# Delta rule: vector lengths by a product with a matrix of ones over 512 moving columns, square root and reciprocal on the full-width rows, and a new order of the parts

## The edit

The squares of a head's keys, meta keys and queries become the moving operand (512, 16 and 512 columns) of three products whose weight is a 128 by 128 matrix of ones, so that each sum stands at once on all partitions, in the banks `nk`, `nm` and `nq`. ScalarE takes the square roots from those banks into a tile of 128 x 2 x 528. VectorE takes the reciprocals there in place, 528 columns for keys and 512 for queries, at the start of `UNIT_K` and `UNIT_Q`, and multiplies with them. The nine one-column products, the nine turns (`SCALES`), the bank `ss` and the small VectorE part `LENGTHS` are gone. Beside that the parts stand in another order on TensorE and VectorE: the meta head's decays (`DECAYS_M`, `ARG_M`) come first instead of last, `DECAYS_F` follows behind them, the meta rounds stand about half a round later, the last subtraction of a finished head (`tail3`) is a part of its own, and in the scan `UNIT_K` stands ahead of `state2`, `UNIT_Q` ahead of `state3`, and `CONV_2.3` ahead of `scan4`. The parts of the first head are reordered too, and ScalarE does `LENGTHS` ahead of `SPLIT_V` there.

```diff
--- before.py
+++ after.py
@@ -1080,7 +1080,7 @@
         k_tok = sbuf(nc, ctx, "dn_k_tok", [P, NC5, DK])
-        inv_len = sbuf(nc, ctx, "dn_inverse_lengths", [P, 2 * NC5])
+        length = sbuf(nc, ctx, "dn_lengths", [P, 2, TOK])
         gz = sbuf(nc, ctx, "dn_gate_z", [P, SEQ])
@@ -1117,8 +1117,8 @@
-        early = Banks(core, [("q", 2), ("pm0", 3), ("k", 3), ("pm1", 5), ("v", 5), ("pm2", 2), ("bf", 6),
-                             ("bb", 6), ("bm", 6), ("nq", 2), ("ss", 3), ("nk", 3), ("nm", 5), ("z", 6), ("kk", 5), ("kkm", 5)], DH)
+        early = Banks(core, [("q", 2), ("pm0", 3), ("k", 3), ("pm1", 5), ("v", 5), ("pm2", 2), ("bm", 6),
+                             ("bf", 6), ("bb", 6), ("nq", 2), ("nk", 3), ("nm", 5), ("z", 6), ("kk", 5), ("kkm", 5)], DH)
         order = [("qk", 7), ("tk", 0), ("tv", 0), ("tm", 0)]
@@ -1140,22 +1140,22 @@
         pe_levels = ("turn0 PROJ_Q.0 first1 meta_keys PROJ_Q.1 second1 PROJ_Q.2 PROJ_Q.3 "
-                     "turn1 meta_turn0 DECAYS_F PROJ_Q.4 first2 PROJ_Q.5 second2 meta_first1 PROJ_Q.6 PROJ_Q.7 "
-                     "turn2 tail PROJ_K.0 first3 meta_second1 PROJ_K.1 PROJ_K.2 second3 meta_turn1 PROJ_K.3 "
-                     "turn3 meta_first2 PROJ_K.4 DECAYS_B first4 meta_second2 PROJ_K.5 token_k second4 meta_turn2 PROJ_K.6 "
-                     "PROJ_K.7 turn4 meta_first3 DECAYS_M PROJ_V.0 first5 meta_second3 PROJ_V.1 PROJ_V.2 second5 token_v "
+                     "turn1 meta_turn0 DECAYS_M PROJ_Q.4 first2 PROJ_Q.5 DECAYS_F second2 meta_first1 PROJ_Q.6 PROJ_Q.7 "
+                     "turn2 tail PROJ_K.0 first3 meta_second1 PROJ_K.1 PROJ_K.2 second3 PROJ_K.3 meta_turn1 "
+                     "turn3 PROJ_K.4 DECAYS_B first4 meta_first2 PROJ_K.5 token_k second4 meta_second2 PROJ_K.6 "
+                     "PROJ_K.7 turn4 meta_turn2 PROJ_V.0 PROJ_V.1 first5 meta_first3 PROJ_V.2 second5 meta_second3 token_v "
                      "PROJ_V.3 turn5 PROJ_V.4 PROJ_V.5 first6 token_m PROJ_V.6 second6 PROJ_V.7").split()
-        pe_scan = ("values0 PROJ_Z0 update0 PROJ_Z1 SUMS state1 values1 PROJ_Z2 update1 PROJ_Z3 state2 SCALES values2 PROJ_Z4 "
+        pe_scan = ("values0 PROJ_Z0 update0 PROJ_Z1 SUMS state1 values1 PROJ_Z2 update1 PROJ_Z3 state2 values2 PROJ_Z4 "
                    "update2 state3 PROJ_Z5 values3 update3 state4 values4 KEYS QUERIES update4 PROJ_Z6 PROJ_Z7").split()
...
         act_scan = "scan0 SPLIT_V LENGTHS scan1 scan2 scan3 scan4".split()
-        dve_levels = ("turn0 conv_v first1 scores meta second1 tail0 turn1 tail1 first2 meta_turn0 second2 "
-                      "turn2 meta_first1 CONV_0.1 first3 ARG_F meta_second1 second3 tail2 meta_turn1 "
-                      "turn3 CONV_0.2 meta_first2 first4 CONV_0.3 meta_second2 second4 CONV_0.4 meta_turn2 "
-                      "turn4 ARG_B CONV_1.1 meta_first3 first5 CONV_1.2 meta_second3 second5 CONV_1.3 turn5 ARG_M CONV_1.4 "
-                      "first6 second6").split()
-        dve_scan = ("scan0 CONV_2.1 state0 scan1 CONV_2.2 state1 LENGTHS scan2 CONV_2.3 state2 scan3 UNIT_K state3 UNIT_Q "
+        dve_levels = ("turn0 conv_v first1 scores meta second1 tail0 turn1 tail1 first2 meta_turn0 ARG_M second2 "
+                      "turn2 meta_first1 CONV_0.1 first3 ARG_F meta_second1 second3 tail2 "
+                      "turn3 meta_turn1 tail3 CONV_0.2 first4 CONV_0.3 meta_first2 second4 CONV_0.4 meta_second2 "
+                      "turn4 ARG_B meta_turn2 CONV_1.1 first5 CONV_1.2 meta_first3 second5 CONV_1.3 meta_second3 turn5 "
+                      "CONV_1.4 first6 second6").split()
+        dve_scan = ("scan0 CONV_2.1 state0 scan1 CONV_2.2 state1 scan2 UNIT_K state2 scan3 UNIT_Q state3 CONV_2.3 "
                     "scan4 BOTH MATRIX").split()
@@ -1255,8 +1255,7 @@
-                    early.wait_read(pe, "nk", h)
-                    early.wait_read(pe, "nm", h)
+                    pe.wait_ge(s["len_ready"], 4 * h + 2)
                     early.wait_free(pe, "kk", h)
@@ -1265,7 +1264,7 @@
-                    early.wait_read(pe, "nq", h)
+                    pe.wait_ge(s["len_ready"], 4 * h + 4)
                     bk.wait_free(pe, "qk", h)
@@ -1323,24 +1322,11 @@
                         pe.wait_ge(s["sq_ready"], 2 * hn + 2)
-                        early.wait_free(pe, "ss", hn)
-                        for i, t in [(i, t) for i in range(2) for t in range(NT + i)]:
-                            last = nc.tensor.matmul(out("ss")[0:rows(t), NC5 * i + t:NC5 * i + t + 1],
-                                                    sq_meta[:, :] if t == NT else sq[:, i, t, :],
-                                                    ones[:, 0:1], start=True, stop=True)
-                        early.fills("ss", last)
-                    elif part == "SCALES":
-
-                        pe.wait_ge(s["len_ready"], hn + 1)
-                        for name, i in (("nk", 1), ("nm", 1), ("nq", 0)):
+                        for name, squares in (("nk", sq[:, 1, :, :]), ("nm", sq_meta[:, :]), ("nq", sq[:, 0, :, :])):
                             early.wait_free(pe, name, hn)
-                            if name == "nm":
-                                last = along_rows(out("nm")[:, 0:P], inv_len[:, 2 * NC5 - 1:2 * NC5])
-                            else:
-                                for t in range(NT):
-                                    last = along_rows(out(name)[:, t * P:(t + 1) * P],
-                                                      inv_len[:, NC5 * i + t:NC5 * i + t + 1])
-                            early.fills(name, last)
+                            cols = META if name == "nm" else SEQ
+                            early.fills(name, nc.tensor.matmul(out(name)[:, 0:cols], ones[:, :], squares,
+                                                               start=True, stop=True))
@@ -1491,8 +1477,8 @@
-                run(pe, ["PROJ_Q", "PROJ_K", "DECAYS_F", "PROJ_V", "DECAYS_B", "DECAYS_M", "SUMS"]
-                    + [f"PROJ_Z{kc}" for kc in range(KC)] + ["SCALES", "KEYS", "QUERIES"],
+                run(pe, ["DECAYS_M", "DECAYS_F", "PROJ_Q", "DECAYS_B", "PROJ_K", "PROJ_V"] + [f"PROJ_Z{kc}" for kc in range(4)]
+                    + ["SUMS"] + [f"PROJ_Z{kc}" for kc in range(4, KC)] + ["KEYS", "QUERIES"],
                     pe_levels, pe_scan, this, following, tail, ahead)
@@ -1547,19 +1533,17 @@
                     elif part == "EXP_DECAY":
-                        early.wait_read(act, "bm", hn)
+                        early.wait_read(act, "bb", hn)
                         nc.scalar.activation(dec[:, :, :], dec[:, :, :], ACT.Exp, scale=-1.0).then_inc(s["dec_ready"], 1)
...
-                        early.wait_full(act, "ss", hn)
-                        nc.scalar.activation(inv_len[:, 0:NT], out("ss")[:, 0:NT], ACT.Sqrt, bias=eps[:, 0:1],
-                                             scale=float(DK))
-                        nc.scalar.activation(inv_len[0:META, 2 * NC5 - 1:2 * NC5],
-                                             out("ss")[0:META, 2 * NC5 - 1:2 * NC5], ACT.Sqrt,
-                                             bias=eps[0:META, 1:2])
-                        early.reads("ss", nc.scalar.activation(
-                            inv_len[:, NC5:NC5 + NT], out("ss")[:, NC5:NC5 + NT], ACT.Sqrt, bias=eps[:, 1:2]))
+                        for name, i, first_col, cols, scale in (("nk", 1, META, SEQ, 1.0), ("nm", 1, 0, META, 1.0),
+                                                                ("nq", 0, META, SEQ, float(DK))):
+                            early.wait_full(act, name, hn)
+                            early.reads(name, nc.scalar.activation(
+                                length[:, i, first_col:first_col + cols], out(name)[:, 0:cols], ACT.Sqrt,
+                                bias=eps[:, i:i + 1], scale=scale))
@@ -1586,7 +1570,7 @@
                     elif part == "copy_k":
-                        early.wait_read(act, "nk", h)
+                        act.wait_ge(s["len_ready"], 4 * h + 2)
                         nc.scalar.activation(k_scan[:, :], qk[:, 1, META:TOK], ACT.Copy)
@@ -1620,8 +1604,8 @@
                 setup.wait_tables(act)
-                run(act, ("TAPS GATES PROJ_Q PROJ_K BETAS SPLIT_Q EXP_F EXP_B EXP_DECAY SPLIT_K SILU_0 SILU_1 PROJ_V "
-                          "SPLIT_V LENGTHS").split(),
+                run(act, ("TAPS GATES EXP_F BETAS EXP_B PROJ_Q EXP_DECAY SPLIT_Q PROJ_K SILU_0 SPLIT_K SILU_1 PROJ_V "
+                          "LENGTHS SPLIT_V").split(),
                     act_levels, act_scan, this, following, tail)
@@ -1665,7 +1649,7 @@
                     pool.wait_ge(s["expb_ready"], 2 * h + 2)
-                    early.wait_read(pool, "nq", h)
+                    pool.wait_ge(s["len_ready"], 4 * h + 4)
                     if before is not None:
@@ -1693,9 +1677,9 @@
                 pool.wait_ge(s["tables_in"], 32)
-                weighted_decays(0, True)
                 squares_q(0)
```

(30 more changed lines are left out.)

## The computation

```python
def l2norm(x):
    xf = x.astype(jnp.float32)
    return (xf * lax.rsqrt(jnp.sum(jnp.square(xf), -1, keepdims=True) + RMS_EPS)).astype(x.dtype)

def deltanet_branch(q, k, v, z, a, bgate, conv_w, a_log, dt_bias, norm_g):
    ...
    qkv = jax.nn.silu(depthwise_conv(jnp.concatenate([q, k, v], -1), conv_w))
    q, k, v = jnp.split(qkv, [DN_QK, 2 * DN_QK], axis=-1)
    q = l2norm(q.reshape(B, L, DN_HEADS, DN_DK)) * (DN_DK ** -0.5)
    k = l2norm(k.reshape(B, L, DN_HEADS, DN_DK))
    ...
    g = -jnp.exp(a_log) * jax.nn.softplus(a + dt_bias)
    beta = jax.nn.sigmoid(bgate)
    out = jnp.zeros_like(v)
    for d in range(2):
        ...
        o = chunked_gated_delta(to_chunks(seq(q), not bwd), ...)
        out = out + seq(from_chunks(o, L, not bwd))
    o = rms_norm(out, norm_g).reshape(B, L, DN_V)
    return o * jax.nn.silu(z)
```

## Baseline

| | before |
|---|---|
| time, median of 3 runs (lowest to highest) | 2383.56 us (2378.56 to 2386.79) |
| time of the profiled execution | 2377.89 us |
| its span | 2376.1 us |
| mean granted TensorE clock | 0.989 of full speed |
| busy over the span: TensorE / VectorE / ScalarE / GpSimd | 94% / 67% / 43% / 44% |
| busy in 746 to 806 us, about one head: TensorE / its weight loads / VectorE / ScalarE / GpSimd | 54.75 / 47.60 / 42.88 / 28.63 / 31.63 us of 60.00 |
| granted clock in 746 to 806 us | 1.00 |

### One profiled run, no edit

One profiled execution on the slowest core, in us unless ns is written; L12 is line 12 of the kernel. 1 busy time (PEld: TensorE's weight loads), 2 busy tenths in 40 slices (PEclk: granted clock), 3 DMA queues, 4 the chain that ended last, 5 costly groups with the idle time before them and its releaser, 6 DMA issues. The chain is left out here.

```text
span 2376.1 us, 43004 instructions
## 1 busy us (share of the span) xinstructions
PE 2241.6 (94%) x14036; PEld 1335.1 (56%) x14129; DVE 1592.9 (67%) x3456; ACT 1014.1 (43%) x1803; POOL 1047.6 (44%) x732
## 2 busy tenths in 40 slices
PE   7999998997999999879999999989999999999998
PEld 6444443446777788754655655646666444444443
DVE  7435243104777777632606789889999599998887
ACT  4322323224444444332223443439999344443331
POOL 4412412324555555535324778777776322222220
PEclk9999999998999999989999999999999999999999
DMA  5412302221111111023233789879998899999993
GB/s 205 124 37 71 106 26 87 65 67 63 37 36 35 35 35 35 1 78 102 88 125 107 252 291 304 280 256 317 398 380 312 295 380 389 389 389 363 357 350 146
DMA packets 174313, 440.38 MB, mean 185 GB/s; under 512 B 17408, under 2 KB 83584, under 8 KB 174096
## 3 DMA queue, kind: packets, MB, share of 16 engines
q1 hardware_dynamic: 132752, 288.20, 35.2%
q0 software_dynamic: 36864, 134.23, 15.6%
q10 hardware_dynamic: 4608, 16.78, 1.7%
HBM read 395.11 MB, written 44.04 MB: 185 GB/s over the span
## 5 line engine op out<-in xcount | busy, mean ns | idle before, releaser
L2200 POOL TENSOR_TENSOR hid_u_lo<-hid_u,hid_u_hi 128x1024 bf16<-128x1024 f32 x128 | 290.2, 2268 | 167.4 <-ACT hid_u_hi L2184 161.3
L150 PE MATMUL bank<-hT_hi,hid_u_hi 128*128 128x384 bf16 x1024 | 335.2, 327 | 17.2 <-POOL hid_u_lo L2200 7.4
L214 POOL TENSOR_TENSOR w_shared_lo<-w_raw,w_shared_hi 128x1024 bf16<-128x1024 f32 x72 | 155.1, 2177 | 418.0 <-ACT w_shared_hi L209 361.3
L150 PE MATMUL bank<-hT_hi,hid_u_lo 128*128 128x384 bf16 x1024 | 335.0, 327 | 0.0
L150 PE MATMUL bank<-hT_lo,hid_u_hi 128*128 128x384 bf16 x1024 | 335.0, 327 | 0.0
L2184 ACT ACTIVATE hid_u_hi<-hid_u 128x1024 bf16<-128x1024 f32 x128 | 134.9, 1055 | 208.5 <-PE bank L150 197.6
L150 PE MATMUL bank<-hT_hi,w_shared_hi 128*128 128x264 bf16 (+2 forms) x699 | 200.5, 295 | 7.9 <-ACT dn_conv_out L1514 4.8
L150 PE MATMUL bank<-hT_lo,w_shared_hi 128*128 128x264 bf16 (+2 forms) x699 | 200.3, 295 | 1.4 <-ACT ex_grid L2378 1.2
L150 PE MATMUL bank<-hT_hi,w_shared_lo 128*128 128x264 bf16 (+2 forms) x699 | 200.3, 295 | 0.3
L2891 PE MATMUL bank<-w_shared_lo,ex_gated_hi 128*128 128x512 bf16 x384 | 145.5, 379 | 5.1 <-DVE ex_gated_lo L2973 4.3
L150 PEld LDWEIGHTS bank<-hT_hi,hid_u_hi 128*128 128x128 bf16 x1024 | 100.4, 98 | 87.4 <-issue 23.9
(11 more groups left out here) (514 smaller groups left out, 5620.2 us busy)
## 6 DMA issues: line engine op xcount, KB each, us to landing
hid_u<-in_peer_u SPq DMA_DIRECT2D x128, 512.0 KB, 4.7
ex_v<-in_peer_v SPq DMA_DIRECT2D x128, 512.0 KB, 7.4
w_raw<-in_w_ret SPq DMA_DIRECT2D x60, 512.0 KB, 4.3
expert_hidden<-hid_gelu SPq DMA_DIRECT2D x128, 192.0 KB, 3.9
ex_gated<-expert_hidden SPq DMA_DIRECT2D x128, 192.0 KB, 5.2
w_raw<-in_w_dn SPq DMA_DIRECT2D x32, 512.0 KB, 3.7
expert_weights<-ex_grid ACTq DMA_DIRECT2D x32, 512.0 KB, 6.7
ex_weights<-expert_weights SPq DMA_DIRECT2D x64, 256.0 KB, 6.2
```

Source lines behind the costliest of these rows:

```text
L150: last = nc.tensor.matmul(out, left[l], right[r], start=start and i == 0, stop=stop and i == len(PASSES) - 1)
L214: self.nc.gpsimd.tensor_tensor(self.pairs[slot][1][:, m % 4, :, :], self.raw[:, m % self.RING, :, :], self.pairs[slot][0][:, m % 4, :, :], ...
L2200: self.nc.gpsimd.tensor_tensor(self.us[1][:, m % 2, :, :], self.u32[:, m % RING, :, :], self.us[0][:, m % 2, :, :], ALU.subtract).then_inc ...
```

## On the chip

Change in run time: +1.3%.

The changed kernel takes 2415.61 us (median of 4, 2413.68 to 2420.81) against 2385.18 us (median of 4, 2378.56 to 2389.19) of the kernel before: a ratio of 1.0133, 95% interval 1.0114 to 1.0152. It is 30.4 us slower.

The account below looks back on a forecast made before the run. The scan's chain of waits between VectorE and TensorE sets the pace: 7.6 us a head exposed, 6.8 net of the turns, less 2 for the order, about 4.8; times 8 is 38 us, plus a little for square roots: 2423 us, 2396 to 2450.

Parts of the forecast that it names:

- The price of a wide reciprocal: VectorE's reciprocals of 528 and 512 columns: 5.5 to 7.7 ns a column, 3 to 4.2 us each, with multiply about 4.7.
- What of it is exposed: Scan, ahead of two state updates: each reciprocal with its multiply exposes about 3.8 us beyond the gap, 7.6 a head.
- 0.9 us as free: VectorE between two scan rounds: some 0.9 us of work fits the gap without delaying the state.
- The saved products and turns: TensorE without block sums and nine turns, with wide products added: about 1.2 us a head saved, perhaps 0.8 on the chain.
- its 1.8 us: TensorE: estimated time the two wide f32 products give back against the removed block sums (1.84 us) and turns (1.15 us).
- The reordering: TensorE's waits for the meta rounds and last decays go away, counted as 2 us a head saved.
- The other way, faster: Rival, chance 0.11: reciprocal runs like any pass, 0.7 us, fits the gap; about 4 us a head saved, 2352 us.

## Review

### Why the prediction was right

**The main cause.** The time rose because two VectorE reciprocals per head, over 528 and 512 f32 columns, take 3.44 and 3.34 us each and stand between a scan round's values and its state. With an ordinary pass of 0.76 us in place of each (keys and queries are then only roughly scaled) and all else as changed, the kernel took 2373.0 us instead of 2415.6, and was 12 us faster than the kernel before. The prediction said so: slower, by the width of the reciprocals, 2423 us in a range of 2396 to 2450. It is 7 us above the measured median. The mechanism held; that the size came out so near is partly luck, as its terms show. They are compared in the two profiles, as means over heads 2 to 7.

**The price of a wide reciprocal** was read from two narrow ones, 163 ns for 4 columns and 209 for 10, as 5.5 to 7.7 ns a column, and put at 4 us. It is 6.2 ns a column, 3.4 us: right in kind, 0.6 us too long each, some 10 us over eight heads. The traces agree that it is several times as slow as an ordinary pass (0.76 us for a conv step of the same width), but 6.2 ns were measured, and that decides.

**What of it is exposed.** The prediction took 0.9 us as free between two rounds and the rest of reciprocal and multiply, 3.8 us, as exposed, twice a head: 7.6 us. The 0.9 us hold. From a round's values to its state it takes 3.18 us longer behind the keys' reciprocal and 3.26 us longer behind the queries', 6.4 us a head together. Reciprocal and multiply last 4.1 and 4.0 us, where 4.7 were forecast.

**The saved products and turns** were put at 0.8 us a head on the chain. That was right: the step in which the nine turns stood on TensorE fell from 1.87 to 1.00 us. The products themselves save nothing, since the narrow sums (734.00 to 735.90 us before) and the wide ones (681.77 to 683.71 us after) both hold TensorE for 1.9 us; the prediction gave no rows for its 1.8 us. A wide form with passes in place of the reciprocals, 2373.0 us, is still no faster than the old narrow form in the same order, 2372.4 us, because each pass brings its state 0.7 us later. What the wider square roots cost was not taken apart.

**The reordering** was put at 2 us a head from TensorE's waits for the meta rounds (12.1 us in seven heads) and for the last decays (9.2 in six). Both waits all but vanished, the levels fell from 41.5 to 39.8 us, and the new order alone took 2372.4 us against 2385.2, 1.6 us a head. A wait for `dn_conv_out` grew beside that, from 1.8 to 5.5 us in six heads.

**What the prediction did not name** is the clock. TensorE, made to wait 3 us twice a head, was granted 0.63 and 0.57 of full speed just behind the two waits of one head, and 0.95 over a head instead of 1.00. The steps behind the waits, with the same work in the same order, took 1.7 us a head longer than with passes in place of the reciprocals (1.6 us longer than in the kernel before); 0.4 us of it came back in shorter levels. With three pieces of TensorE's gate projection moved into each wait the clock read 1.00 in the 12 us of a scan around both reciprocals, and the kernel took 2406.7 us, 9.0 less than the change. Not all of the 9.0 us is clock and idling: the scan fell by 3.3 us a head, of which 0.9 lies ahead of the first reciprocal, where pieces of the gate projection no longer stand on the chain, and the levels lost 1.4 us for want of those pieces. The Trainium skill describes this in "TensorE: Matmul & The Clock Gate", section "What's actually happening": a gate sets the array's clock by how busy it has lately been. The trace agrees with its rows at 0.63 and 0.57, each behind a stretch with TensorE busy for about a quarter.

**The sum.** Forecast were 7.6 - 0.8 - 2 = 4.8 us a head. Measured were 6.4 for the reciprocals, 0.9 saved by the turns, 1.6 for the slower TensorE and 1.7 saved in the levels, 5.4 us a head. The overrated reciprocal (1.2 us too much) and the clock (1.6 us put at nothing) all but cancelled. The two profiled executions are 43 us apart, more than the 38 forecast, and the medians 30, which is less: on which side the forecast misses depends on the runs compared.

**The other way, faster,** rested on a reciprocal as quick as any pass, fitting the gap. Tried, such passes didn't quite fit: a pass with its multiply took 1.4 us where 0.9 are free, and TensorE waited 7.3 us for the state in six heads. Its 2352 us was too low against 2373.0, since it counted 4 us a head where the prediction's own terms give at most 3.2 (1.2 for products and turns, 2 for the order).

**What stays open:** how the 9 us part exactly between clock, filled waits and moved pieces; why the clock dips where TensorE has not waited (0.68 at 732 to 736 us with the new order alone, behind 4 us of full work); and why the runs of the kernel before spread from 2377.9 to 2390.3 us. Their mean granted clock falls as they get longer (0.989 in the quickest, 0.981 in the slowest), which fits such dips but doesn't show that they are the cause.

### What to carry to other kernels

Invert where the tensor is narrow: a reciprocal costs 6.2 ns for each column it runs over, so nine turns on TensorE (1.15 us) after a reciprocal over 10 columns (0.2 us) are cheaper than 1,040 columns of reciprocal (6.8 us). Price an operation by its slope over the shapes the trace has, not by the price of other passes of the same width. And before putting a part between two steps of a chain, compare its length with the gap there: the next engine waits behind it, and here TensorE came back from the wait at the lower clock. Take the effect of a change per head from the same steps of both kernels, not from one total: here two errors of over 1 us a head hid behind a sum that fitted.

### What the runs showed of the hardware that was not expected

- VectorE's f32 reciprocal grows nearly in line with its columns: 209 ns for 10, 3343 for 512, 3444 for 528; a two-operand pass over 528 takes 0.71 to 0.76 us, so the reciprocal is 4.5 to 4.9 times as long.
- The granted clock read 0.63 and 0.57 in the 4 us behind stretches in which TensorE had been busy for 1.03 of 4.20 us and 1.11 of 4.00 us; where gate products filled the same stretches (3.28 and 2.28 of 4.00 us busy) it read 1.00. With the new order alone it also read 0.68 in 4 us of full work behind 4 us of full work (732 to 736 us).
- The f32 product with a 128 by 128 weight of ones over 512 columns shows as two records of 592 ns and two weight loads of 192 ns. The records of one moving column that it replaced show 250 ns each, but they overlap: sixteen of them lie within 1.84 us. All the narrow sums of a head take TensorE 1.9 us, and all the wide ones too.
